# Inverse roots by Ln and Exp on ScalarE, and the first projections between the token tiles of a one-step decoder trunk

## Chip, core and metric

The kernel runs on one core of a Trainium2 chip, as one program with one launch. A core has TensorE (matrix products into eight PSUM banks), VectorE, ScalarE, GpSimd (POOL in the profile) and SyncE (SP, whose queue issues most transfers), each with its own stream of instructions, which wait for one another by semaphores. The metric is the time of one execution on the device in microseconds, lower is better.

## What is computed

One step of a decoder trunk with one layer, in float32, for 512 prompt tokens and 8 sample tokens of width 1024:

```
h = rms_norm(x);  p = h @ w_in                       # 2560 columns: 14 chunks of 128 for RWKV-7, 6 for attention
kk = k * k_k per head; kk = kk / max(sqrt(sum(kk * kk)), 1e-12)
y  = [ RWKV-7 delta rule over tokens, group norm, gate | window attention with sinks ] @ w_out
x += y
x += cross_attention(rms_norm(x), memory keys and values)     # 256 memory rows, themselves rms-normed
x += top-2 of 32 experts(rms_norm(x))
return rms_norm(x), new states and caches
```

with `rms_norm(x) = x * rsqrt(mean(x * x) + 1e-5) * gain` and the group norm `(y - mean) * rsqrt(var + 64e-5)` per head.

## The kernel before

Tokens lie in five tiles: four of 128 prompt tokens and one of the 8 sample tokens (520 columns in all once they are transposed). A tile's 1024 features are turned by eight transposes on TensorE into two PSUM banks ("xT", L989 to L997); VectorE multiplies each bank by the gain and writes it to `hA` (`first_gained`, L2111). The rows aren't normed ahead of the first products: chunks 12 to 15 of the projection (`RAW_CHUNKS`) are made from the unnormed rows and multiplied by the inverse norm after (L2143); for the other chunks GpSimd scales `hA` first (L873).

The order of the front is written out by hand in `FRONT_ORDER`, and every engine walks the same list. `("proj", j)` is chunk j of `w_in`: two halves of 260 columns, eight products each (`project`, L1020), which ScalarE copies out of PSUM (L1822). `("rstd", 0)` spreads the inverse norms over the partitions, `("par", 0)` turns small parameters, `("rows", 0)` norms the memory rows, `("mT", 0)`, `("mem", 0)` transpose and project them, `("lora", 0)` are the low-rank products. Then, for the four chunks c of the keys: `("pre", c)` prepares key squares and bonus products on VectorE, `("sums", c)` sums them per head on TensorE (`norm_k` and `bonus`, two halves each) and evacuates, and `("post", c)` on VectorE makes the RWKV operands (`after_sums`, L2185).

PSUM banks are given out in one list (`bank_plan`): entry n of the list uses bank n mod 8, and TensorE may fill it only when the entry eight places before has been emptied (`reuse`, L593). So the order of the list sets which late emptying holds up which product. For instance the first half of chunk 3 reuses the bank of the first bonus half of key chunk 0, which VectorE empties in L2196.

Each inverse norm takes two engines. ScalarE sums the squares of a row (Square with an accumulator) and takes the square root with 1/n as its scale and epsilon as its bias (L1808 for the token rows, L1813 for the memory rows, L1995 for the two later norms, L2084 for the last). VectorE takes the reciprocal (L2103, L2108, L2488, L2712) and multiplies. The key norms are 128 by 520 elements per chunk: ScalarE takes the root out of PSUM (L1859), VectorE the maximum with 1e-12 (L2191), the reciprocal (L2192) and the product (L2193), and then empties the bonus banks (L2196). The group norm has a root on ScalarE (L1980) and a reciprocal on VectorE (L2435, step "rinv" of `RECUR_ORDER`). ScalarE's table loads are placed automatically ahead of a function whose table isn't loaded; on ScalarE the exponentials of the decays (L1862 to L1865) follow the roots of each key chunk.

On SP's queue the first transfers are, in order: token tile 0, the identity, the gain, tiles 1, 2 and 3, the sample rows, the first half of the weights of chunks 12 to 15 (the columns of chunks 12 and 13, 1 MB, L669), their second half (L670), then small rows and parameters, the tables, the memory rows and further weights.

ScalarE's stream begins with the norms of the five token tiles and of the two memory tiles; it comes to the first copy of a projection after those.

After the front come the recurrence over chunks of 64 tokens with the window attention between its steps (`RECUR_ORDER`), the output projection, the cross attention and the router (`CROSS_ORDER`), 32 expert blocks, and the last norm (`final_rows`, L2708), whose rows are stored tile by tile.

Of the kernel before, what the change touches and what calls it, by code (L numbers as in the profile page):

```python
# [10 lines left out]
ALU = mybir.AluOpType  # L11
# [3 lines left out]
P = 128  # L15
D = 1024
# [3 lines left out]
NT = SEQ + NS  # L20
# [14 lines left out]
L2_EPS = 1e-12  # L35
# [22 lines left out]
FRONT_ORDER = [("proj", 12), ("rstd", 0), ("par", 0), ("proj", 13), ("rows", 0), ("proj", 14), ("lora_in", 0), ("proj", 15), ("mT", 0), ("lora", 0), ("mem", 0),  # L58
# [15 lines left out]
for _t in range(1, TILES - 1):  # L74
# [41 lines left out]

def tile_rows(t):
    return P if t < TILES else NS
# [12 lines left out]
def bank_plan():  # L131

    g = []
    for t in range(TILES + 1):
        g += [(("xT", t, i), "v") for i in range(2)]
    for what, n in FRONT_ORDER:
        if what == "proj":
            g += [(("proj", n, s), "a") for s in range(2)]
# [19 lines left out]
    for what, t, n in RECUR_ORDER:  # L158
# [7 lines left out]
        else:  # L166
# [22 lines left out]
                  "rinv": [],  # L189
# [36 lines left out]
def small_kernel(nc, A, O):  # L226
# [13 lines left out]
    with ExitStack() as ctx:  # L240
        def sem(name):
            return ctx.enter_context(nc.semaphore(name))
# [258 lines left out]
        s_ms = sem("token_norms_inverted")  # L501
# [13 lines left out]
        s_cs = sem("decay_sums_ready")  # L515
        s_ep = sem("decay_factors_ready")
# [11 lines left out]
        s_dev = sem("y_deviations_ready")  # L528
# [124 lines left out]
        def _(sp):  # L653
# [11 lines left out]
            for t in range(1, TILES):  # L665
# [303 lines left out]
        def _(pe):  # L969
# [18 lines left out]
            pe.wait_ge(s_first, 16)  # L988
            for t in range(TILES + 1):  # L989
# [19 lines left out]
            def norms_spread():  # L1009

                pe.wait_ge(s_ms, TILES + 1)
# [8 lines left out]
            def project(j, halves=(0, 1)):  # L1020
# [9 lines left out]
                for s in halves:  # L1030
                    o = reuse(pe, ("proj", j, s))
                    for k in range(KD):
                        mm(o[:, 0:HALF], w[:, k, (j % 4) * P:(j % 4 + 1) * P], hA[:, k, s * HALF:(s + 1) * HALF],
                           k == 0, k == KD - 1)
                    close()
# [85 lines left out]
            done(pe, ("xT", 4, 1))  # L1121
            for what, n in FRONT_ORDER:
                if what == "proj":
                    project(n)
# [669 lines left out]
        def _(act):  # L1794
# [6 lines left out]

            act.wait_ge(s_eps, 1)
            for t in range(TILES + 1):
# [4 lines left out]
                act.activation(ms, ms, ACT.Sqrt, scale=1.0 / D, bias=small[0:R, 41:42]).then_inc(s_sq, 1)  # L1808
            act.wait_ge(s_mem, 16)
            for t in range(2):  # L1810
                ms = small[:, 5 + t:6 + t]
                link(act.activation(junk, memX[:, t, :], ACT.Square, accum_out=ms))
                act.activation(ms, ms, ACT.Sqrt, scale=1.0 / D, bias=small[:, 41:42]).then_inc(s_sq, 1)  # L1813
# [5 lines left out]
            def projected(key, o):  # L1819
                _, j, s = key  # L1820
                dst = PR[:, j, 1 + s * HALF:1 + (s + 1) * HALF] if j < RW else SQ[:, j - RW, s * HALF:(s + 1) * HALF]
                return act.copy(dst, o[:, 0:HALF])  # L1822
# [18 lines left out]

            for what, n in FRONT_ORDER:
                if what == "proj":
                    from_psum([("proj", n, s) for s in range(2)], projected)
# [9 lines left out]
                elif what == "mem":  # L1854
                    from_psum([(key, t) for key in ("mk", "mv", "mkT") for t in range(2)], memory)
                elif what == "sums":
# [3 lines left out]
                                                            o[:, 0:HALF], ACT.Sqrt))  # L1860
# [40 lines left out]
            for what, t, n in RECUR_ORDER:  # L1901
# [75 lines left out]
                elif what == "rstd":  # L1977
                    lo, hi = GROUPS[t]
                    done(act, ("var", hi - 1))
                    act.activation(rs[:, lo:hi, :], rs[:, lo:hi, :], ACT.Sqrt, scale=1.0 / HD,  # L1980
                                   bias=small[:, 40:41]).then_inc(s_dev, 1)
# [8 lines left out]
            def row_norm(key, t):  # L1990
# [4 lines left out]
                act.activation(ms, ms, ACT.Sqrt, scale=1.0 / D, bias=small[0:R, 41:42]).then_inc(s_sq2, 1)  # L1995
# [51 lines left out]
            act.activation(ee, ee, ACT.Exp).then_inc(s_exp2, 1)  # L2047
            bG, bA, bY = [banks[2], banks[6]], banks[3], [banks[4], banks[5]]
# [21 lines left out]
            with act.Else():  # L2070
                act.wait_ge(s_pY, NE)
            combined = 0
            for t in FINAL_ORDER:
# [10 lines left out]
                act.activation(ms, ms, ACT.Sqrt, scale=1.0 / D, bias=small[0:R, 41:42]).then_inc(s_sq3, 1)  # L2084

        @block.vector
        def _(dve):
# [9 lines left out]
            link(dve.memset(small[:, 40:41], GN_EPS))  # L2097
            dve.memset(small[:, 41:42], EPS).then_inc(s_eps, 1)
            def norm_inverted(t):
                R = tile_rows(t)  # L2100
                dve.wait_ge(s_sq, t + 1)
                ms = small[0:R, t:t + 1]
                dve.reciprocal(ms, ms).then_inc(s_ms, 1)  # L2103

            def memory_rows(t):
                dve.wait_ge(s_sq, 6 + t)
                ms = small[:, 5 + t:6 + t]
                link(dve.reciprocal(ms, ms))  # L2108
# [14 lines left out]
            for t in range(TILES + 1):  # L2123
                norm_inverted(t)
# [60 lines left out]
            def after_sums(c):  # L2185
# [600 lines left out]
```

## Time and profile before

| | |
|---|---|
| median of three runs | 734.71 us (734.16 to 734.82) |
| the profiled execution | 733.37 us, span 731.4 us, so 1.97 us around the span |
| mean granted clock of TensorE | 0.952 |
| TensorE products, share of the span | 661.3 us, 90% |
| VectorE, ScalarE, GpSimd | 362.8 us, 224.0 us, 108.1 us |

The span goes from the first to the last instruction of the program in one profiled execution. The views used below are the page with busy time by engine, busy time by stretch with the granted clock, the list of waits, the timeline of an engine, the chain of work that ended last, and the transfers of a tensor with the time from issue to landing. Durations of TensorE are modelled, since its products are pipelined. The names show memory, not tensors: nearly all of SBUF is one region, `arena`, so that lines tell more than names; L973 is every product and L977 every transpose outside the experts.

### The profile page before, as it was taken

The numbers are of one execution on the slowest core, as the hardware profiler recorded it, in microseconds if no ns is written. First come the engines' busy times: TensorE is split into PE (matmuls) and PEld (weight loads), VectorE is DVE, ScalarE is ACT, GpSimd is POOL, SyncE is SP. The second block draws the span as 40 slices with busy tenths as digits, with TensorE's granted clock in tenths as the row PEclk, the third lists the DMA queues.
The fourth block names the chain that finished last, engine by engine and source line by source line (L and its number), as shares of the span: only waits on it lengthen the run. The fifth ranks groups of instructions, "written<-read, shape, count | busy, mean of one in ns | idle before, by whom it ended". The sixth has DMA issues, their size and how long they took to land.

```text
span 731.4 us, 15784 instructions
## 1 busy us (share of the span) xinstructions
PE 661.3 (90%) x6732; PEld 490.2 (67%) x6732; DVE 362.8 (50%) x774; ACT 224.0 (31%) x568; POOL 108.1 (15%) x138
## 2 busy tenths in 40 slices
PE   6999999899988989897899999999988899999933
PEld 6874788788877877787755447875545577777711
DVE  3430026999227888775642241457766622222217
ACT  5250113333514443356322011424312022222224
POOL 0040000000065950000000000000000233433210
PEclk9999999999999999987799999999899999999966
DMA  8933305000110010024033803334669699999635
GB/s 272 362 116 114 116 1 172 1 0 1 53 53 33 4 61 5 4 68 174 8 116 81 334 0 116 126 84 138 230 238 391 244 378 409 405 406 404 253 146 224
DMA packets 44698, 115.98 MB, mean 159 GB/s; under 512 B 10339, under 2 KB 14877, under 8 KB 43324
## 3 DMA queue, kind: packets, MB, share of 16 engines
q1 hardware_dynamic: 39172, 104.30, 38.9%
q0 software_dynamic: 4864, 8.53, 3.2%
q10 hardware_dynamic: 592, 2.13, 0.7%
q8 instruction: 54, 0.88, 0.5%
q14 instruction: 16, 0.13, 0.0%
HBM read 107.98 MB, written 16.25 MB: 170 GB/s over the span
## 4 chain that ended last, share of the span: by engine, by line
PE 73%; DVE 20%; issue 2%; ACT 2%; DMA 2%; SPq 0%; POOLq 0%; ACTq 0%; DVEq 0%
PE bank L973 51%; PE bank L1717 8%; PE bank L977 6%; PE bank L1731 4%; PE bank L1703 3%; DVE arena L2192 1%; DVE arena L2357 1%; PE bank L1725 1%; DVE arena L2389 1%; DMA arena<-pair_d 1%; DVE arena L2251 1%; DVE arena L2278 1%; DMA arena<-in_x_prompt 1%; DVE arena L2713 1%; ACT arena L2024 1%
## 5 line engine op out<-in xcount | busy, mean ns | idle before, releaser
L973 PE MATMUL bank<-arena 64*64 64x64 f32 (+11 forms) x4932 | 493.0, 304 | 43.9 <-DMA arena<-pair_d 10.6
L973 PEld LDWEIGHTS bank<-arena 64*64 64x64 f32 (+4 forms) x4932 | 356.0, 157 | 170.2 <-issue 104.7
L1717 PEld LDWEIGHTS bank<-arena 128*64 128x64 f32 x1024 | 57.1, 135 | 19.8 <-issue 19.8
L977 PE MATMUL bank<-arena 128*128 128x128 f32 (+4 forms) x392 | 55.2, 293 | 11.2 <-DMA arena<-in_tables 4.7
L928 POOL DMA_INDIRECT arena<-hn_d,arena x16 | 16.7, 1046 | 328.5 <-DVE arena L2649 308.5
L977 PEld LDWEIGHTS bank<-arena 128*128 128x128 f32 (+4 forms) x392 | 48.8, 162 | 22.9 <-issue 6.7
L1717 PE MATMUL bank<-arena 128*64 128x128 f32 x1024 | 62.0, 272 | 0.2 <-DVE arena L2673 0.2
L2673 DVE TENSOR_TENSOR arena<-bank,arena 128x512 f32<-128x512 f32 x32 | 22.0, 692 | 53.1 <-PE bank L1703 53.1
L1822 ACT COPY arena<-bank 128x260 f32<-128x260 f32 x40 | 14.8, 376 | 102.2 <-PE bank L973 102.2
L932 POOL DMA_INDIRECT pair_d<-arena x32 | 31.8, 993 | 60.5 <-ACT arena L2058 51.4
L1731 PE MATMUL bank<-arena 128*64 128x512 f32 x128 | 34.6, 618 | 0.9 <-ACT arena L2054 0.9
L2058 ACT COPY arena<-bank 128x512 f32<-128x512 f32 x32 | 18.8, 586 | 45.3 <-PE bank L1731 45.3
L1994 ACT ACTIVATE arena<-arena 128x1024 f32<-128x1024 f32 (+1 forms) x10 | 10.6, 1056 | 67.9 <-DVE arena L2481 49.3
L2148 DVE COPY arena<-arena 128x9 f32<-128x9 f32 x14 | 2.4, 172 | 58.2 <-ACT arena L1822 57.9
L2481 DVE TENSOR_TENSOR arena<-arena,bank 128x512 f32<-128x512 f32 x14 | 9.5, 686 | 40.8 <-PE bank L973 40.8
L881 POOL TENSOR_TENSOR arena<-arena 128x256 f32<-128x256 f32 x8 | 4.9, 618 | 152.5 <-PE bank L973 152.5
L2684 DVE TENSOR_TENSOR arena<-arena,bank 128x64 f32<-128x64 f32 x32 | 7.1, 222 | 39.3 <-ACT arena L2052 39.3
L1703 PE MATMUL bank<-arena 128*128 128x128 f32 x128 | 22.4, 299 | 0.1
L2389 DVE TENSOR_TENSOR arena<-arena,bank 64x256 f32<-64x256 f32 x40 | 16.8, 420 | 9.0 <-PE bank L973 8.3
L2054 ACT COPY arena<-bank 128x64 f32<-128x64 f32 x32 | 6.8, 213 | 42.7 <-PE bank L1725 42.7
L1703 PEld LDWEIGHTS bank<-arena 128*128 128x128 f32 x128 | 16.7, 194 | 2.7 <-DMA arena<-hn_d,arena 0.5
L2547 DVE TENSOR_REDUCE arena<-bank 128x2 f32<-128x512 f32 x8 | 5.5, 691 | 24.3 <-PE bank L973 24.2
(262 smaller groups left out, 583.1 us busy)
## 6 DMA issues: line engine op xcount, KB each, us to landing
arena<-in_w_exp_gate SPq DMA_DIRECT2D x32, 512.0 KB, 11.8
arena<-in_w_exp_up SPq DMA_DIRECT2D x32, 512.0 KB, 13.7
arena<-in_w_exp_down SPq DMA_DIRECT2D x32, 512.0 KB, 14.1
arena<-in_w_in SPq DMA_DIRECT2D x4, 2048.0 KB, 8.8
arena<-in_x_prompt SPq DMA_DIRECT2D x8, 512.0 KB, 5.8
arena<-in_w_out SPq DMA_DIRECT2D x2, 2048.0 KB, 8.2
arena<-in_cache_mem_k SPq DMA_DIRECT2D x8, 512.0 KB, 7.9
arena<-in_cache_mem_v SPq DMA_DIRECT2D x8, 512.0 KB, 3.9
```

The costliest lines, as they stand in the source:

```text
L928: pool.indirect_dma_start(dst, None, hn_d, bass.IndirectOffsetOnAxis(rows.bitcast(U32), 0), bounds_check=NT - 1, oob_is_err=False).then_in ...
L932: pool.indirect_dma_start(half_rows, bass.IndirectOffsetOnAxis(rows.bitcast(U32), 0), src, None, bounds_check=2 * PAIRS_E - 1, oob_is_err= ...
L973: last[0] = pe.matmul(out, lhsT, rhs, start=start, stop=stop, skip_group_check=True)
L977: last[0] = pe.transpose(out, in_, ident[0:n, 0:n])
L1703: ins = pe.transpose(bX[(2 * p + i) % 3][:, k * P:(k + 1) * P], xk[:, 4 * i + k, :], ident)
L1717: ins = pe.matmul(o[BS * g:BS * g + BS, 0:2 * BS].rearrange("p (a f) -> p a f", a=2), rows[:, k, :], w[:, 0:2, lo:lo + BS], start=k == 0, ...
L1731: ins = pe.matmul(bY[b % 2][BS * n:BS * n + BS, :], actT, wdn[b % NW][:, n * 512:(n + 1) * 512], start=True, stop=True, skip_group_check=True)
L1822: return act.copy(dst, o[:, 0:HALF])
L1994: link(act.activation(junk[0:R, :], x[0:R, t, :], ACT.Square, accum_out=ms))
L2058: act.copy(yb[b % NB3], bY[b % 2][:, :]).then_inc(s_ay, 1)
L2389: ins = tt(Xj[n % 2][64 - b:128 - b, :, :], Xj[1 - n % 2][b:b + 64, :, :], part[64 - b:128 - b], ALU.add)
L2673: tt(xTe[p % 2][:, 4 * i:4 * i + 4, :], bX[n % 3][:, :].rearrange("p (k n) -> p k n", k=4), g, ALU.mult) \
```

## The change

Two things are done. All inverse roots become `exp(-0.5 * ln(v / n + eps))` on ScalarE alone, which calls five table loads by hand; VectorE's reciprocals of roots and the step "rinv" go away. The key norm becomes Relu of (sum - 1e-24) out of PSUM, then Ln with a bias of 1e-24, then Exp, and VectorE empties the bonus banks before it waits for it. And the start gets an order of its own: token tiles 0 and 1 are turned, then the first 256 columns of chunk 12 are projected, tile 2 is turned, the first 256 columns of chunk 13 are projected, tile 3 and the sample rows are turned, and the other 264 columns of chunk 12 follow; the first half of the first weights is loaded ahead of tiles 2 and 3. ScalarE makes the norms of the memory rows behind the copies of chunk 13. The diff, cut:

```diff
+START_ORDER = (("xT", 0), ("xT", 1), ("proj", 12, 0), ("xT", 2), ("proj", 13, 0), ("xT", 3), ("xT", 4), ("proj", 12, 1))
-FRONT_ORDER = [("proj", 12), ("rstd", 0), ("par", 0), ("proj", 13), ("rows", 0), ("proj", 14), ...
+FRONT_ORDER = [("rstd", 0), ("par", 0), ("proj", 13), ("rows", 0), ("proj", 14), ...
+def halves_left(j):
+    return [s for s in range(2) if ("proj", j, s) not in START_ORDER]
+def half_of(j, s):
+    middle = 2 * P if j in RAW_CHUNKS[:2] else HALF
+    return slice(0, middle) if s == 0 else slice(middle, NT)
...
+            sp.dma_start(x[:, 1, :], A["x_prompt"][0, P:2 * P, :]).then_inc(s_x[1], 16)
+            _, s, src, k = loads[0]
+            sp.dma_start(weights(("w_in", 3))[:, :, 0:2 * P], src[:, :, 0:2 * P]).then_inc(s_wfirst, 16)
+            for t in range(2, TILES):
                 sp.dma_start(x[:, t, :], A["x_prompt"][0, t * P:(t + 1) * P, :]).then_inc(s_x[t], 16)
             sp.dma_start(x[0:NS, 4, :], A["x_sample"][:, 0, :]).then_inc(s_x[4], 16)
-            _, s, src, k = loads[0]
-            sp.dma_start(weights(("w_in", 3))[:, :, 0:2 * P], src[:, :, 0:2 * P]).then_inc(s_wfirst, 16)
             sp.dma_start(weights(("w_in", 3))[:, :, 2 * P:], src[:, :, 2 * P:]).then_inc(s_w[s], 16)
...
-            done(pe, ("xT", 4, 1))
+            for what, n, *half in START_ORDER:
+                if what == "xT":
+                    tokens_turned(n)
+                else:
+                    done(pe, ("xT", 1 if half[0] == 0 else 4, 1))
+                    project(n, half)
...
+            def inverse_root(v, n, eps):
+                link(act.activation(v, v, ACT.Ln, scale=1.0 / n, bias=eps))
+                return act.activation(v, v, ACT.Exp, scale=-0.5)
+            act.preload_act_table_set("natural_log_exp_and_others")
...
-                act.activation(ms, ms, ACT.Sqrt, scale=1.0 / D, bias=small[0:R, 41:42]).then_inc(s_sq, 1)
+                inverse_root(ms, D, small[0:R, 41:42]).then_inc(s_sq, 1)
...
+            from_psum([key for key in START_ORDER if key[0] == "proj"], projected)
...
+                elif what == "rows":
+                    act.wait_ge(s_mem, 16)
+                    for t in range(2):
+                        ms = small[:, 5 + t:6 + t]
+                        link(act.activation(junk, memX[:, t, :], ACT.Square, accum_out=ms))
+                        inverse_root(ms, D, small[:, 41:42]).then_inc(s_sq, 1)
+                    act.preload_act_table_set("sigmoid_and_others")
...
                 elif what == "sums":
                     from_psum([("norm_k", n, s) for s in range(2)],
-                                                            o[:, 0:HALF], ACT.Sqrt))
+                                                            o[:, 0:HALF], ACT.Relu, bias=small[:, 44:45]))
+                    done(act, ("norm_k", n, 1))
+                    link(act.activation(sq[n % 2], sq[n % 2], ACT.Ln, bias=small[:, 45:46]))
+                    act.activation(sq[n % 2], sq[n % 2], ACT.Exp, scale=-0.5).then_inc(s_nrm, 1)
...
-                done(dve, ("norm_k", c, 1))
-                link(ts(norm, norm, L2_EPS, None, ALU.max))
-                link(dve.reciprocal(norm, norm))
-                link(tt(kk, kk, norm, ALU.mult))
                 for s in range(2):
                     o = filled(dve, ("bonus", c, s))
                     dve.tensor_copy(yT[:, c, s * HALF:(s + 1) * HALF], o[:, 0:HALF]).then_inc(evac["v"], 1)
+                dve.wait_ge(s_nrm, c + 1)
+                link(tt(kk, kk, norm, ALU.mult))
+                done(dve, ("bonus", c, 1))
                 link(tt(b, kk, aa[:, c, :], ALU.mult))
```

Three more table loads by hand stand behind the memory projections (Ln and Exp), ahead of the experts (Silu) and ahead of the last norm (Ln and Exp). The waits for the token norms go to ScalarE's counter `s_sq` instead of VectorE's.

## Rows read from the trace of the kernel before

**Rows 1.** The page: busy time, share of the span and instructions.

```profile
PE 661.3 (90%) x6732; PEld 490.2 (67%) x6732; DVE 362.8 (50%) x774; ACT 224.0 (31%) x568; POOL 108.1 (15%) x138
```

**Rows 2.** Busy time of each engine from 122 to 168 us, granted clock.

```profile
122.00:168.00 46.00, 43.83 (x192) 36.97 (x191) 44.63 (x70) 18.67 (x33) 0.00 (x0) 0.96 0.00 0
```

**Rows 3.** Waits of TensorE from 119 to 215 us: total, times, longest.

```profile
PE bank L973 <- DVE arena L2196: 2.2, 2, 1.9
```

**Rows 4.** ScalarE's timeline, 119 to 215 us: start, duration, engine, line.

```profile
122.34 0.38 ACT L1822 COPY arena<-bank 128x260 f32<-128x260 f32 x1 [3.13 <-PE bank L973]
122.73 1.28 ACT L1859 ACT_TABLE_LOAD   x1
124.02 0.67 ACT L1859 ACTIVATE arena<-bank 128x260 f32<-128x260 f32 x2
...
127.60 0.38 ACT L1822 COPY arena<-bank 128x260 f32<-128x260 f32 x1 [0.34 <-PE bank L973]
131.10 0.38 ACT L1822 COPY arena<-bank 128x260 f32<-128x260 f32 x1 [3.13 <-PE bank L973]
...
140.22 0.38 ACT L1822 COPY arena<-bank 128x260 f32<-128x260 f32 x1 [4.20 <-PE bank L973]
...
166.53 0.38 ACT L1822 COPY arena<-bank 128x260 f32<-128x260 f32 x1 [3.13 <-PE bank L973]
...
172.26 0.38 ACT L1822 COPY arena<-bank 128x260 f32<-128x260 f32 x1 [0.82 <-PE bank L973]
```

**Rows 5.** Busy time and granted clock behind the longer wait.

```profile
135.40:138.80 3.40, 3.40 (x10) 2.64 (x9) 3.30 (x10) 0.62 (x2) 0.00 (x0) 0.50 0.00 0
```

**Rows 6.** The chain that ended last, 0 to 48 us: start, duration, what.

```profile
7.38 6.32 PE bank L977 x32
...
13.96 8.49 PE bank L973 x42
...
23.60 21.24 PE bank L973 x96
```

**Rows 7.** Transfers: tile 1, tile 2, first half of the weights; issue, then landing.

```profile
L666 SPq DMA_DIRECT2D arena<-in_x_prompt x1: 432/432/432, 2.1 to 2.1; - x1
...
DMA to landing us min/median/max: 5.2/5.2/5.2
...
L666 SPq DMA_DIRECT2D arena<-in_x_prompt x1: 432/432/432, 2.6 to 2.6; - x1
...
DMA to landing us min/median/max: 6.4/6.4/6.4
...
L669 SPq DMA_DIRECT2D arena<-in_w_in x1: 670/670/670, 3.9 to 3.9; - x1
...
DMA to landing us min/median/max: 9.7/9.7/9.7
```

**Rows 8.** VectorE's timeline, 0 to 30 us: products that empty tile 1.

```profile
8.53 0.69 DVE L2116 TENSOR_TENSOR arena<-bank,arena 128x512 f32<-128x512 f32 x1 [1.10 <-PE bank L977]
9.38 0.69 DVE L2116 TENSOR_TENSOR arena<-bank,arena 128x512 f32<-128x512 f32 x1 [0.16 <-PE bank L977]
```

**Rows 9.** The chain, 395 to 582 us: eight transposes.

```profile
424.45 0.87 PE bank L977 x8
```

**Rows 10.** VectorE's timeline, 119 to 215 us: first reciprocal and bonus copies.

```profile
130.01 3.40 DVE L2192 RECIPROCAL arena<-arena 128x520 f32<-128x520 f32 x1
...
134.18 0.76 DVE L2196 COPY arena<-bank 128x260 f32<-128x260 f32 x2
```

**Rows 11.** ScalarE's timeline, 0 to 130 us: a function of 520 columns.

```profile
41.50 0.64 ACT L1850 ACTIVATE arena<-arena 128x520 f32<-128x520 f32 x1
```

**Rows 12.** The chain, 690 to 732 us: root and reciprocal of the last tile.

```profile
726.56 0.30 ACT arena L2084
...
726.89 0.17 DVE arena L2712
```

**Rows 13.** The chain, 395 to 582 us: a tile's output product.

```profile
410.71 13.74 PE bank L973 x32
```

More of the change, by code:

```diff
@@ L133, in bank_plan @@
     g = []
-    for t in range(TILES + 1):
-        g += [(("xT", t, i), "v") for i in range(2)]
+    for what, n, *half in START_ORDER:
+        g += [(("xT", n, i), "v") for i in range(2)] if what == "xT" else [(("proj", n, half[0]), "a")]
     for what, n in FRONT_ORDER:
         if what == "proj":
-            g += [(("proj", n, s), "a") for s in range(2)]
+            g += [(("proj", n, s), "a") for s in halves_left(n)]
         elif what == "rstd":
@@ L985, in kept_busy, with tokens_turned @@
                     mm(o[:, :], ident, arena[:, at["swamask"]:at["swamask"] + 512])
-            pe.wait_ge(s_first, 16)
-            for t in range(TILES + 1):
+            def tokens_turned(t):
                 R = tile_rows(t)
@@ L1119, in turned_by_token @@
                 by_token(0, 0)
-            done(pe, ("xT", 4, 1))
+            pe.wait_ge(s_first, 16)
+            for what, n, *half in START_ORDER:
+                if what == "xT":
[3 more added lines that the diff above has]
+                    project(n, half)
             for what, n in FRONT_ORDER:
                 if what == "proj":
-                    project(n)
+                    project(n, halves_left(n))
                 elif what == "rstd":
@@ L1820, in projected @@
                 _, j, s = key
-                dst = PR[:, j, 1 + s * HALF:1 + (s + 1) * HALF] if j < RW else SQ[:, j - RW, s * HALF:(s + 1) * HALF]
-                return act.copy(dst, o[:, 0:HALF])
+                cols = half_of(j, s)
+                dst = PR[:, j, 1 + cols.start:1 + cols.stop] if j < RW else SQ[:, j - RW, cols]
+                return act.copy(dst, o[:, 0:cols.stop - cols.start])
             def lora_sigmoid(key, o):
@@ L1840, in rows_by_token @@
                     act.copy(tokXs[t % 2][i], o[:, :]).then_inc(evac["a"], 1)
+            from_psum([key for key in START_ORDER if key[0] == "proj"], projected)
             for what, n in FRONT_ORDER:
                 if what == "proj":
[L1844 removed]
+                    from_psum([("proj", n, s) for s in halves_left(n)], projected)
+                elif what == "rows":
[5 more added lines that the diff above has]
+                    act.preload_act_table_set("sigmoid_and_others")
                 elif what == "last":
@@ L1979, in _ @@
                     done(act, ("var", hi - 1))
-                    act.activation(rs[:, lo:hi, :], rs[:, lo:hi, :], ACT.Sqrt, scale=1.0 / HD,
-                                   bias=small[:, 40:41]).then_inc(s_dev, 1)
+                    inverse_root(rs[:, lo:hi, :], HD, small[:, 40:41]).then_inc(s_rs, 1)
                 elif what == "wkvT":
@@ L1994, in row_norm @@
                 link(act.activation(junk[0:R, :], x[0:R, t, :], ACT.Square, accum_out=ms))
-                act.activation(ms, ms, ACT.Sqrt, scale=1.0 / D, bias=small[0:R, 41:42]).then_inc(s_sq2, 1)
+                inverse_root(ms, D, small[0:R, 41:42]).then_inc(s_sq2, 1)
             def rows_written(t):
@@ L2083, in _ @@
                 link(act.activation(junk[0:R, :], x[0:R, t, :], ACT.Square, accum_out=ms))
-                act.activation(ms, ms, ACT.Sqrt, scale=1.0 / D, bias=small[0:R, 41:42]).then_inc(s_sq3, 1)
+                inverse_root(ms, D, small[0:R, 41:42]).then_inc(s_sq3, 1)
         @block.vector
@@ L2097, in _ @@
             link(dve.memset(small[:, 40:41], GN_EPS))
+            link(dve.memset(small[:, 44:45], -L2_EPS2))
+            link(dve.memset(small[:, 45:46], L2_EPS2))
             dve.memset(small[:, 41:42], EPS).then_inc(s_eps, 1)
[L2099 to L2103, printed above, removed]
             def memory_rows(t):
@@ L2432, in _ @@
                         yT[:, 0:4, ts_], ALU.mult, ALU.add).then_inc(evac["v"], 1)
-                elif what == "rinv":
-                    dve.wait_ge(s_dev, t + 1)
-                    dve.reciprocal(rs[:, GROUPS[t][0]:GROUPS[t][1], :], rs[:, GROUPS[t][0]:GROUPS[t][1], :]) \
-                        .then_inc(s_rs, 1)
                 elif what == "rb":
```

27 lines of the change are left out of this document (9 added, 18 removed), and 4 rows, old and new, of the table RECUR_ORDER.

## Prediction

> **What bounds the kernel now.** I read the page first. TensorE is busy for 90% of the span, VectorE for half, ScalarE for a third [rows 1]. So a saving on VectorE or ScalarE is worth something only where TensorE waits for it, and the change, which mostly moves work off VectorE and takes table loads off ScalarE, has to be priced at TensorE's waits.
>
> The busy time by stretch comes next. Between 122 and 168 us VectorE is busy for 44.63 of 46 us: here alone it is close to setting the pace [rows 2]. The list of waits of that stretch says what TensorE loses to it: two waits on line 2196, 2.2 us in all, 1.9 in one piece [rows 3]. Line 2196 is the copy of the bonus sums out of a bank that the next projection needs. It stands behind the reciprocal of line 2192.
>
> How much that wait really costs is better read from ScalarE's timeline, because ScalarE empties each half chunk as soon as TensorE has filled it. From one emptying to the next, with one group of head sums between them, takes 127.60 - 122.34 = 5.26 us where nothing is late. Around the first wait it takes 140.22 - 131.10 = 9.12 us, around the second 172.26 - 166.53 = 5.73 us [rows 4]. The losses are 3.86 and 0.47, together 4.33 us, twice what the list of waits names. The granted clock explains the rest: right behind the longer wait it is 0.50 for 3.4 us, the lower of its two levels (1.2 instead of 2.4 GHz), so 1.7 us of work are lost after the wait has ended [rows 5].
>
> The start is the other place. The chain is TensorE without a break: transposes from 7.38, projections from 13.96 [rows 6]. Tile 2 lands at 2.6 + 6.4 = 9.0 us [rows 7] and TensorE reaches it at about 9.1 (below); the 32 transposes from 7.38 on, tiles 1 to 3 and the sample rows, run as one piece. So neither tile 2 nor tile 3 is waited for. One more thing must be read off durations. The clock column claims 1.00 from the start, but four transposes take 9.38 - 8.53 = 0.85 us here [rows 8], while eight take 0.87 us later [rows 9]. So TensorE begins at 1.2 GHz; the first chunk's projection, in the stretch from 13.96, already runs at 2.4 GHz.
>
> **The change, part by part.**
>
> *Reciprocals of the key norms.* Removed per chunk: one maximum and one reciprocal of 3.40 us [rows 10]. Four chunks, three of them inside the tight stretch, so VectorE's 44.6 us there fall to below 35. Besides, the bonus copies now stand ahead of the norm. The bonus copies of chunk 0, from 134.18 on behind the reciprocal, move to where the reciprocal stood, 130.0 [rows 10]; the wait of 1.9 us ended with the first of them, at 134.5, so TensorE began to want it at about 132.7, later than it now comes. The second wait goes with it, as VectorE is by then two reciprocals ahead, 6.8 us. Gain 4.33. Bounds: 2.2, if the low clock had another cause, to 4.33. I take 4.33: the low stretch begins right behind the wait.
>
> The added wait is VectorE's on the exponential. Queued behind it are the rest of that chunk's operands and the next mixing step, and TensorE needs neither before the head sums of chunk 2, six half chunks of 131.10 - 127.60 = 3.5 us on [rows 4]. ScalarE's part is Relu in place of Sqrt, then Ln and Exp of 520 columns, bounded by the sigmoid of 520 columns, 0.64 us each [rows 11], against two table loads of 1.28 that fall away per chunk. The square root of chunk 0 began at 124.02 behind its load [rows 4]; Exp ends by 124.02 + 0.67 + 2 x 0.64 = 126.0, and VectorE comes at 130. Hidden, with 4 us to spare.
>
> *Table loads.* All automatic loads go, five written ones come. None lay on the chain: they sit between what TensorE gives ScalarE, as the two of 1.28 us behind 122.34 do [rows 4]. Nothing gained. If that cover were gone a load would cost its 1.28 us.
>
> *Row norms elsewhere.* Each loses a reciprocal on VectorE (0.17) and gains one Exp of the size of the Sqrt (0.30) on ScalarE; where the chain passes through both, 0.14 us worse. In the last tile it does [rows 12]. The three reciprocals before it on VectorE's chain give at most 3 x 0.17 back, the head groups' and router's share is as small. I put -0.2 for all (bounds -0.5 and +0.3). Around the output projection the norms lie behind products of 13.7 us [rows 13].
>
> *The start order.* The first half of the weights moves ahead of tiles 2 and 3 on SP's queue; these two, the sample rows and nothing else are issued later. Between the landings of tile 2 (9.0) and of the weights' first half (3.9 + 9.7 = 13.6) 1.5 MB arrived, so 3.0 us per MB [rows 7]. Behind tile 1 (2.1 + 5.2 = 7.3) the 1 MB then lands at 10.4, tile 2 at 11.9, tile 3 at 13.4 (0.5 MB each). TensorE ends tile 1 at 7.38 + 2 x 0.85 = 9.1 [rows 6, 8] and now waits for the weights until 10.4: 1.3 us that were not there, to do work that could have been tile 2. Not under 1.0, since the first half chunk also needs VectorE's last product of tile 1, which ends at 9.38 + 0.69 = 10.1 [rows 8].
>
> Then the clock. In the kernel before, the unbroken run that ends at 2.4 GHz begins at 7.38; now it begins at 10.4. I let the rise follow it, 3.0 us later. Of these 1.3 are waiting, so 1.7 us more of work run at half rate: 0.85. The start loses 1.3 + 0.85 = 2.2 us. Bounds: 0.5 (wait 1.0, rise at the same time, so that the wait takes the place of slow work) and 3.7 (rise another 3.0 later). I take 2.2; no row shows projections at the low level here, and a dense projection should do no less than transposes did.
>
> The Trainium skill (DMA: Bandwidth & Descriptors, Bandwidth) gives about 358 GB/s for one core's loads; by it, an estimate, the 1 MB takes 2.9 us instead of 3.0 to 3.1 and the start loses 0.1 to 0.2 less. The sum goes by the rows.
>
> Later in the front nothing else moves on the chain: ScalarE's memory norms now stand behind chunk 13, but TensorE works through to 44.84 [rows 6] before it transposes those rows. Tile 2 and 3 are there before the first half chunk ends (10.4 + at least 3.5 us).
>
> *Sum.* -4.33 + 2.2 - 0.2 = -2.3 us. Against the profiled execution, 733.37 (span 731.4 and 1.97 around it), that is 731.1. The median of the runs shown lies 1.34 above the profiled one, so I predict 734.71 - 2.3 = 732.4.
>
> **The rivals.** *Early rise.* Projections lift the clock sooner than transposes do, and it rises when it rose before. The wait then replaces slow work: 1.3 - 0.65 = 0.65 at the start, in all -3.9, 730.8. For it: the new work in that stretch is denser. Against: transposes alone lifted the clock ahead of 13.96 [rows 6].
> The Trainium skill (TensorE: Matmul & The Clock Gate, Part 4) says that transposes do not count as busy in the way matmuls do, which would make this rival; the trace disagrees in that the clock rose here behind transposes only.
>
> *The clock takes it back.* The half-rate stretch after the old wait is not saved but falls somewhere else, since all later work shifts by some microseconds against whatever sets the clock. Then only 2.2 of the 4.33 are won: -2.2 + 2.2 - 0.2, 734.5, no change. For it: the mean granted clock in the stretch is 0.96 and other stretches are low too. Against: in this stretch the engine is then never idle.
>
> *Late weights, the slow side.* The first half of the weights shares the transfer engines with all that is queued behind it, tiles 2 and 3 and the weights' second half, so that all 3 MB land together, at 7.3 + 3 x 3.0 = 16.3. TensorE waits 7.2 us and loses 8.05 at the start: +3.5, 738.2. It decides from a landing at 12.8 on, where the start costs the 4.5 us that the rest gives. Against: the transfers landed in the order of issue, spaced by their size [rows 7].
>
> *The wait stays.* VectorE, still busy for three quarters of the stretch, is late with the bonus copies all the same. The start is paid and nothing won: +2.0, 736.7. Against it stand the 2.7 us between 130.0 and 132.7, and more at each later chunk.
>
> **How the numbers follow.** Chances: forecast 0.47, early rise 0.15, clock takes it back 0.20, late weights 0.07, wait stays 0.06, the rest mixtures. Alone the forecast reaches from 731.2 to 733.6. The range that leaves out two in ten goes from early rise past the no-change case: 730.2 to 735.4. What a measurement can tell from no change is 0.2%, 1.5 us: below 733.2 is faster, above 736.2 slower. Most of the forecast and all of early rise are faster, the clock case is the same, late weights and the staying wait slower: 0.60, 0.28, 0.12.
>
> **What would show it.** Right: no wait on line 2196's copy and 5.26 us between the emptyings in all four groups; a granted clock of 1.00 through the middle; a new wait of 1.0 to 1.5 us of TensorE for in_w_in at about 9 us; four transposes at 0.85 us up to there, the first half chunk of 12 longer than 3.5 us; the projection of chunk 14 some 2 us later than before, and 212 us reached some 2 us earlier. Wrong: weights landing after 12, no rise of the clock by 17 us, or a wait of VectorE on ScalarE's Exp that TensorE feels.

## The result, and the profile after

The changed kernel takes 728.92 us (median of 14 runs, 725.74 to 733.84), the kernel before 733.39 us (14 runs, 729.96 to 740.41). The ratio is 0.9944, with a 95% interval of 0.9916 to 0.9971: 4.1 us faster, between 2.1 and 6.2. Timed again it was 729.23 against 734.16 us, ratio 0.9929 (0.9903 to 0.9956). The forecast had the sign, but said 2.3 us, and its 732.4 lies above what was measured; 728.92 is below the lower end of its range, 730.2.

Executions of one and the same kernel differ by 8 to 10 us here, so a single trace may mislead. The first trace of the changed kernel is of the slowest of its 14 executions, 733.84 us. Its page begins:

```profile
span 732.0 us, 15772 instructions
PE 664.2 (91%) x6732; PEld 491.8 (67%) x6732; DVE 344.4 (47%) x744; ACT 213.4 (29%) x583; POOL 107.9 (15%) x138
```

VectorE lost 18.4 us of work against [rows 1] and ScalarE 10.6. TensorE is busy for 2.9 us more.

**The middle.** Busy time from 122 to 168 us in the changed kernel (stretch, length, then TensorE, weight loads, VectorE, ScalarE, GpSimd, then the granted clock):

```profile
122.00:168.00 46.00, 46.00 (x211) 39.66 (x210) 42.70 (x84) 16.25 (x36) 0.00 (x0) 1.00 0.01 3
```

TensorE is now busy without a gap, at the clock 1.00 throughout, where [rows 2] has 43.83 and 0.96. VectorE is busy for 42.70 us of the stretch, not for under 35 as forecast: it gets through 84 instructions there instead of 70, so work from behind fills the time that the reciprocals leave. The emptyings on ScalarE, which gave the loss in [rows 4], now stand like this (the line is 1841):

```profile
125.71 0.38 ACT L1841 COPY arena<-bank 128x260 f32<-128x260 f32 x1 [3.13 <-PE bank L984]
130.97 0.38 ACT L1841 COPY arena<-bank 128x260 f32<-128x260 f32 x1 [1.34 <-PE bank L984]
134.48 0.38 ACT L1841 COPY arena<-bank 128x260 f32<-128x260 f32 x1 [3.13 <-PE bank L984]
139.74 0.38 ACT L1841 COPY arena<-bank 128x260 f32<-128x260 f32 x1 [1.33 <-PE bank L984]
...
166.05 0.38 ACT L1841 COPY arena<-bank 128x260 f32<-128x260 f32 x1 [3.13 <-PE bank L984]
171.31 0.38 ACT L1841 COPY arena<-bank 128x260 f32<-128x260 f32 x1 [1.34 <-PE bank L984]
```

The steps across a group of head sums are 5.26 us (130.97 - 125.71, 139.74 - 134.48, 171.31 - 166.05), and 5.27 in the group cut here: the spacing that the prediction called undisturbed. The inverse norm itself, on ScalarE and then on VectorE, in the same trace:

```profile
126.15 0.92 ACT L1887 ACTIVATE arena<-bank,arena 128x260 f32<-128x260 f32 x2
127.10 0.73 ACT L1890 ACTIVATE arena<-arena 128x520 f32<-128x520 f32 x1
127.86 0.64 ACT L1891 ACTIVATE arena<-arena 128x520 f32<-128x520 f32 x1
```

```profile
132.93 0.76 DVE L2217 COPY arena<-bank 128x260 f32<-128x260 f32 x2
133.60 0.69 DVE L2219 TENSOR_TENSOR arena<-arena 128x520 f32<-128x520 f32 x1
```

Relu (two halves), Ln and Exp end at 128.50; VectorE wants the result at 133.60. The added wait is never felt: VectorE's waits from 119 to 215 us name none on Exp.

**The start.** TensorE's timeline from 0 to 32 us in the changed kernel (start, duration, operation, in brackets the idle time before it and what ended it):

```profile
4.88 1.97 PE L988 MATMUL bank<-arena 128*128 128x128 f32 x8 [4.88 <-DMA arena<-in_tables]
7.08 1.97 PE L988 MATMUL bank<-arena 128*128 128x128 f32 x8 [0.22 <-DMA arena<-in_x_prompt]
11.10 6.68 PE L984 MATMUL bank<-arena 128*128 128x256 f32 x16 [2.05 <-DMA arena<-in_w_in]
17.62 1.04 PE L988 MATMUL bank<-arena 128*128 128x128 f32 x8
18.49 3.62 PE L984 MATMUL bank<-arena 128*128 128x256 f32 x16
```

The first half of chunk 12 takes 6.68 us, the first half of chunk 13, the same work, 3.62. So nearly all of the first runs at the lower level; the clock rises near its end, at about 17.2 us. The weights' first half was issued at 2.57 and landed 8.39 us later, at 10.96; the forecast had 10.4.

For the comparison of many traces I use four marks on ScalarE's timeline: its first emptying for the memory products, the first copy of the samples' rows behind the last key chunk, the first copy of the recurrence, and its first function (Silu) for the experts. From the first to the second mark lies the middle, from the third to the fourth everything between the front and the experts.

| trace | memory products at, us | middle, us | recurrence to first expert, us | span, us |
|---|---|---|---|---|
| before, three traces | 47.29, 48.85, 46.66 | 143.00, 142.99, 143.00 | 367.44, 367.46, 368.27 | 731.4, 733.0, 731.4 |
| changed, first trace | 50.67 | 138.67 | 369.42 | 732.0 |

The middle is 4.33 us shorter. The start is 3.38 us longer than in the first trace of before.

### The profile page after: what moved, and what is told of

It reads as the page before. It is cut to its first block, busy times and chain, and to the rows that moved or that the text cites. A ratio compares the mean times of both kernels' runs of the same rounds, so it can differ in the third digit from the quotient of the medians.

```text
span 732.0 us, 15772 instructions
## 1 busy us (share of the span) xinstructions
PE 664.2 (91%) x6732; PEld 491.8 (67%) x6732; DVE 344.4 (47%) x744; ACT 213.4 (29%) x583; POOL 107.9 (15%) x138
## 4 chain that ended last, share of the span: by engine, by line
PE 80%; DVE 12%; ACT 3%; issue 2%; DMA 2%; SPq 0%; POOLq 0%; ACTq 0%; DVEq 0%
PE bank L984 58%; PE bank L1734 8%; PE bank L988 6%; PE bank L1748 4%; PE bank L1720 3%; DVE arena L2381 1%; DVE arena L2413 1%; PE bank L1742 1%; DMA arena<-in_w_in 1%; DVE arena L2275 1%; DMA arena<-pair_d 1%; DVE arena L2302 1%; ACT arena L2054 1%; ACT arena L1948 1%; DVE arena L2293 1%
## 5 line engine op out<-in xcount | busy, mean ns | idle before, releaser
L984 PE MATMUL bank<-arena 64*64 64x64 f32 (+12 forms) x4932 | 497.5, 307 | 42.1 <-DMA arena<-pair_d 10.0
L1841 ACT COPY arena<-bank 128x260 f32<-128x260 f32 (+2 forms) x40 | 15.0, 376 | 113.2 <-PE bank L984 113.2
L2024 ACT ACTIVATE arena<-arena 128x1024 f32<-128x1024 f32 (+1 forms) x10 | 10.6, 1055 | 69.7 <-DVE arena L2501 49.6
L2413 DVE TENSOR_TENSOR arena<-arena,bank 64x256 f32<-64x256 f32 x40 | 16.8, 420 | 10.2 <-PE bank L984 9.5
L1928 ACT ACTIVATE arena<-arena 128x256 f32<-128x256 f32 (+2 forms) x33 | 15.4, 469 | 7.1 <-DVE arena L2279 7.0
```

Source lines behind the costliest of these rows:

```text
L984: last[0] = pe.matmul(out, lhsT, rhs, start=start, stop=stop, skip_group_check=True)
L1841: return act.copy(dst, o[:, 0:cols.stop - cols.start])
L1928: ins = act.activation(sm[:, h, 0:W], sm[:, h, 0:W], ACT.Exp, bias=stat[0:rows, 8 + h:9 + h], accum_out=stat[0:rows, 16 + h:17 + h])
L2413: ins = tt(Xj[n % 2][64 - b:128 - b, :, :], Xj[1 - n % 2][b:b + 64, :, :], part[64 - b:128 - b], ALU.add)
```

## The experiments

All times are medians, and each ratio is to the runs of the kernel before on the same chip (734.16, 735.19 and 734.42 us in the three timed sets).

**The change once more.** No edit.

> The changed kernel once more, with a second profile, because one trace shows only one execution. Three theories are compared in this call. P: the steps have the sizes of the profile of the changed kernel (start +3.4 us, middle -4.3, rest -0.2), so the sum is about -1 us and the -4 us measured is scatter between executions. E: in most executions the clock rises at the start about when it did before, so the start costs about 0.7 us and the sum is -3.9. R: the inverse roots save 2 to 3 us more in places that were not priced. Here P expects -1, E and R -4 against the kernel before; in the trace P expects the first half chunk of 12 again at about 6.7 us, E at 4 to 5.5 us.

Measured: 729.23 us, ratio 0.9929 (0.9903 to 0.9956), so the gain is real and P's -1 us is out. But the profiled execution, at 732.83 us, looked like the first: memory products at 49.87, middle 138.68, 369.15 us from the recurrence to the first expert, and 6.53 us for the first half chunk of 12, which is P's reading and not E's 4 to 5.5.

**The inverse roots alone**, with the order, the loads and the halves of 260 columns of the old start (the memory rows' norms stay behind the copies of chunk 13; the diff is cut):

```diff
-START_ORDER = (("xT", 0), ("xT", 1), ("proj", 12, 0), ("xT", 2), ("proj", 13, 0), ("xT", 3), ("xT", 4), ("proj", 12, 1))
+START_ORDER = (("xT", 0), ("xT", 1), ("xT", 2), ("xT", 3), ("xT", 4), ("proj", 12, 0), ("proj", 12, 1))
```

> The inverse roots by Ln and Exp with the start as it was before (all five tiles turned first, weights behind the tiles, halves of 260). P and E: -4.5 us (4.33 of the middle and 0.2 elsewhere). R: -6 to -7.5 us.

> The same kernel as roots_only, once more. N: -5. R: -6.5 to -7.

Measured: 727.35 and 726.78 us, ratio 0.9907 (0.9878 to 0.9936) both times, so -6.8 us (from -9.0 to -4.7). The 4.5 of the forecast lies just outside. Middle 138.67 in both traces; memory products at 48.72 and 46.98.

**The start alone**, on the kernel before, with its roots and reciprocals.

> The new start order with the roots and reciprocals of before (the roots of the memory rows stay behind the copies of chunk 13, since the copies have to come first). P: +3.4 us. E: +0.7 us. R: +2.2 to +3.4 us.

Measured: 735.67 us, ratio 1.0018 (0.9997 to 1.0038): +1.3 us, between -0.2 and +2.8. Memory products at 50.39; the middle is 143.01 us, as before.

**The bonus copies first**, and nothing else:

```diff
-                done(dve, ("norm_k", c, 1))
-                link(ts(norm, norm, L2_EPS, None, ALU.max))
-                link(dve.reciprocal(norm, norm))
-                link(tt(kk, kk, norm, ALU.mult))
                 for s in range(2):
                     o = filled(dve, ("bonus", c, s))
                     dve.tensor_copy(yT[:, c, s * HALF:(s + 1) * HALF], o[:, 0:HALF]).then_inc(evac["v"], 1)
+                done(dve, ("norm_k", c, 1))
+                link(ts(norm, norm, L2_EPS, None, ALU.max))
+                link(dve.reciprocal(norm, norm))
+                link(tt(kk, kk, norm, ALU.mult))
+                done(dve, ("bonus", c, 1))
```

> The kernel before with one edit: VectorE empties the bonus banks before it takes maximum, reciprocal and product of the key norm. All of Sqrt and reciprocal stay. P and E: -4.3 us, since the wait on the bank was all that the roots cost. R: -4.3 too, but then less than roots alone by 2 to 3 us. If a reciprocal of 3.4 us per chunk binds elsewhere too: -2 or less, with another wait of TensorE in the middle.

> The same kernel as bonus_copies_first, once more, since the first time it won 4.1 us by the medians where the inverse roots with the old start won 6.8. N: the 2.7 us between them is scatter between executions, and both come to about -5 here. R: it is real, -4 here against -6.5 to -7.

Measured: 730.07 and 728.59 us, ratios 0.9953 (0.9925 to 0.9981) and 0.9916 (0.9892 to 0.9940), so -3.5 and -6.2 us. The middle is 138.67 us in both traces, to the hundredth what the whole change reaches, with every reciprocal still there. VectorE's timeline shows why that is enough (first chunk, and the end of the front):

```profile
129.28 0.76 DVE L2192 COPY arena<-bank 128x260 f32<-128x260 f32 x2
129.95 0.42 DVE L2194 TENSOR_SCALAR arena<-arena 128x520 f32<-128x520 f32 x1
130.41 3.40 DVE L2195 RECIPROCAL arena<-arena 128x520 f32<-128x520 f32 x1
...
190.59 2.53 DVE L2243 TENSOR_TENSOR arena<-arena 128x520 f32<-128x520 f32 x4 [5.50 <-ACT arena L1874]
```

The reciprocal of 3.40 us now stands behind the copies that TensorE waits for, and at the end of the front VectorE has 5.5 us to spare. TensorE's list of waits from 119 to 190 us is empty.

**Only the key norms put back** (on roots_only: table loads for Sqrt and then for Ln and Exp in each chunk, maximum, reciprocal and product on VectorE, the bonus copies ahead of them).

> roots_only with the key norms (and they alone) back at Sqrt, maximum and reciprocal, with the bonus copies still ahead of them. The middle is -4.3 either way. If the key norms carry what roots_only had over bonus_copies_first: -4.2. If the group norm and the row norms carry it: -6.8. N: -5 like the two others.

Measured: 730.77 us, ratio 0.9924 (0.9893 to 0.9955), -5.6 us: between the two readings, it tells neither apart. Middle 138.66.

**The change without its Ln and Exp**: the new start and the bonus copies first.

> start_only with the bonus copies first, so the whole change less its Ln and Exp. If the start costs what start_only showed (+1.5) and the copies give 4.3: -2.8. If Ln and Exp give nothing more than the copies: the same as the change, -4.5 to -5. If the start costs what its profiles show (+3.1): -1.2.

Measured: 730.53 us, ratio 0.9941 (0.9911 to 0.9970), -4.3 us, close to the change itself (0.9929 and 0.9944). Its trace has the first half chunk of 12 at 5.34 us and the memory products at 48.97. What Ln and Exp give beyond the order of the copies cannot be seen in that pair; in roots_only against bonus_copies_first it is 0.6 to 3.3 us, within the intervals. It was put at 0.2. The granted clock of each execution narrows this to an estimate: within the timed sets an execution is on average 4.9 us shorter for each 0.01 more of granted clock. Brought to one clock, 0.953, by that slope, the means of bonus_copies_first are 729.5 and 729.9 us in its two sets and those of roots_only 728.9 and 728.3. Each mean is good to 0.3 to 0.6 us. By this estimate most of the gap between the two sets of bonus_copies_first was the clock, and about 1 us is left for Ln and Exp.

**TensorE kept busy at the start.** Products of a tile of zeros, four ahead of the identity and four behind tile 1 (tile 2 in the kernel with the old start); the results are overwritten:

```diff
+            def warmed(n):
+                for _ in range(n):
+                    mm(banks[7][:, 0:256], SQ[:, 5, 0:P], SQ[:, 5, P:3 * P])
+            pe.wait_ge(s_zero, 1)
+            warmed(4)
             pe.wait_ge(s_first, 16)
...
                     tokens_turned(n)
+                    if n == 1:
+                        warmed(4)
...
+            dve.memset(SQ[:, 5, 0:3 * P], 0.0).then_inc(s_zero, 1)
```

> The changed kernel with TensorE given products of zeros while it waits at the start: four of 256 columns before the identity lands and four between tile 1 and the first weights; they write a bank that is used later, so only the start differs. If the start of the change costs a late rise of the clock, as forecast: the first half chunk of 12 takes 3.5 us instead of 6.6, the memory products start at about 47.5 instead of 49 to 50.7, and the time is 1.5 to 3 us below the change. If the slow first products are slow for another reason (the weights still landing): they stay above 6 us and nothing is won.

Measured: 727.09 us, ratio 0.9907 (0.9880 to 0.9935). By the ratios that is 1.6 us below the change timed again (0.9929); the intervals overlap. TensorE's timeline settles the question:

```profile
1.30 3.60 PE L985 MATMUL bank<-arena 128*128 128x256 f32 x8 [1.30 <-DVE arena L2138]
4.73 1.14 PE L989 MATMUL bank<-arena 128*128 128x128 f32 x8
...
10.67 3.69 PE L985 MATMUL bank<-arena 128*128 128x256 f32 x16 [0.48 <-DMA arena<-in_w_in]
```

Eight transposes of tile 0 take 1.14 us instead of 1.97, and the first half chunk 3.69 instead of 6.68. The memory products start at 47.28 instead of 50.67. So the slow products were slow by the clock alone, and that is nearly the whole price of the new start: without it the mark stands at 47.28, where the old start has it too (46.66 to 48.85 in eight traces), wait for the weights included.

> roots_only with the same products of zeros, four before the identity lands and four behind tile 2. The projections wait for the weights at 13.7 either way, so little can be won: memory products at 46.6 to 47.0, and no second fall of the clock in the first projections (48.6 to 48.7 in two of the traces). Against roots_only -0.5 us on average; +0 to +1.7 if the wait for the weights that grows by it lets the clock fall.

Measured: 731.04 us, ratio 0.9943 (0.9920 to 0.9966), -4.2 us, where -0.5 against roots_only was expected; it came out 2.6 us behind it. The memory products start at 47.28, so there was nothing to win, and the slow first projections of three other traces (below) did not appear. Its twelve executions had a lower granted clock (median 0.951, against 0.956 and 0.954 in the two sets of roots_only). Its traced execution, at 728.30 us, shows no cause for that, so it stays open.

**More traces of the change and of the kernel before.** No edits.

> The changed kernel, one more trace. Its two profiled executions were at the top of its times. If what the prediction lacks lies at the start: memory products at 48 to 49 where the time is below 729. If it lies in the granted clock behind the front: memory products at 50 and the stretch from the recurrence to the first expert shorter than 368 us.

> The kernel before, one more trace, for the same question: its profiled execution was 1 us below its median. Memory products at 47.0 to 48.7, 143.0 us from there to the sample copies, and 367 to 371 us from the recurrence to the first expert.

> The changed kernel, a further trace. If the usual execution differs at the start: memory products at 48.5 to 49.3. If behind the front: memory products at 49.8 to 50.7 and at most 367 us from the recurrence to the first expert.

> The changed kernel, a fifth trace, with the same two readings: memory products at 48.5 to 49.3 (start), or at 49.8 to 50.7 with at most 367 us from the recurrence to the first expert (behind the front).

> The changed kernel, a sixth trace, with the same two readings: memory products at 48.5 to 49.3 (start), or at 49.8 to 50.7 with at most 367 us from the recurrence to the first expert (behind the front).

> The kernel before, a further trace: memory products at 47.0 to 48.9, 143.0 us in the middle, and 367 to 369 us from the recurrence to the first expert as in its two other traces, whatever the time is.

| trace | memory products at, us | middle, us | recurrence to first expert, us | time, us |
|---|---|---|---|---|
| change_look2 | 49.78 | 138.67 | 369.27 | 732.78 |
| change_look3 | 49.94 | 138.67 | 368.95 | 732.78 |
| change_look4 | 49.93 | 138.67 | 366.12 | 729.63 |
| change_look5 | 47.04 | 138.67 | 366.34 | 726.36 |
| before_look2 | 48.85 | 142.99 | 367.46 | 734.96 |
| before_look3 | 46.66 | 143.00 | 368.27 | 733.38 |

Four things can be read here. First, change_look5 has another start. TensorE's timeline:

```profile
4.99 3.64 PE L988 MATMUL bank<-arena 128*128 128x128 f32 x16 [4.99 <-DMA arena<-in_tables]
10.42 3.69 PE L984 MATMUL bank<-arena 128*128 128x256 f32 x16 [1.78 <-DMA arena<-in_w_in]
```

The kernel is the same, the wait for the weights (1.78 us) too, but the clock has risen behind the transposes, before the wait, and the first half chunk runs at 2.4 GHz. The new start then costs nothing: 47.04 is the level of the old start.

Second, change_look3 and change_look4 agree to 0.02 us at each mark from 49.9 us on and still at 309.7 us, at the end of the recurrence; at the end of the span 3.1 us lie between them. Busy time by stretch (the number after GpSimd's is the granted clock), change_look3:

```profile
390.00:545.00 155.00, 146.39 (x672) 90.83 (x673) 69.57 (x153) 32.57 (x89) 0.00 (x0) 0.96 0.45 158
545.00:584.00 39.00, 33.97 (x191) 19.80 (x191) 24.51 (x93) 3.58 (x8) 4.24 (x4) 0.87 0.79 294
```

and change_look4:

```profile
390.00:545.00 155.00, 146.67 (x700) 90.63 (x696) 71.72 (x158) 32.57 (x89) 0.00 (x0) 0.97 0.46 157
545.00:584.00 39.00, 34.08 (x216) 20.71 (x216) 23.73 (x92) 3.79 (x9) 4.25 (x5) 0.91 0.86 324
```

In the same time change_look4 gets more products done at a higher granted clock. Stretches at the low clock fall in different places in two executions of the same instructions.

Third, the middle of before_look3. Its wait on the copy of L2196, its busy time, and ScalarE's emptyings:

```profile
PE bank L973 <- DVE arena L2196: 3.6, 3, 1.9
```

```profile
122.00:168.00 46.00, 42.38 (x192) 35.67 (x191) 44.61 (x71) 19.98 (x36) 0.00 (x0) 1.00 0.00 0
```

```profile
130.47 0.38 ACT L1822 COPY arena<-bank 128x260 f32<-128x260 f32 x1 [3.13 <-PE bank L973]
137.90 0.38 ACT L1822 COPY arena<-bank 128x260 f32<-128x260 f32 x1 [2.51 <-PE bank L973]
...
148.42 0.38 ACT L1822 COPY arena<-bank 128x260 f32<-128x260 f32 x1 [3.13 <-PE bank L973]
154.36 0.38 ACT L1822 COPY arena<-bank 128x260 f32<-128x260 f32 x1 [1.03 <-PE bank L973]
...
164.88 0.38 ACT L1822 COPY arena<-bank 128x260 f32<-128x260 f32 x1 [3.13 <-PE bank L973]
171.63 0.38 ACT L1822 COPY arena<-bank 128x260 f32<-128x260 f32 x1 [1.83 <-PE bank L973]
```

Here the clock is 1.00 throughout; the waits are 3.6 us in three pieces instead of 2.2 in two; the losses are 7.43 - 5.26 = 2.17, 5.94 - 5.26 = 0.68 and 6.75 - 5.26 = 1.49, together 4.34. With and without the low clock the loss is the same. VectorE's copies of the bonus sums show why: first those of key chunks 1 and 2 in the first trace of before (chunk 0 stands in [rows 10]), then those of chunks 0, 1 and 2 in before_look3.

```profile
149.76 0.76 DVE L2196 COPY arena<-bank 128x260 f32<-128x260 f32 x2
167.03 0.76 DVE L2196 COPY arena<-bank 128x260 f32<-128x260 f32 x2
```

```profile
133.54 0.76 DVE L2196 COPY arena<-bank 128x260 f32<-128x260 f32 x2
149.13 0.76 DVE L2196 COPY arena<-bank 128x260 f32<-128x260 f32 x2
166.39 0.77 DVE L2196 COPY arena<-bank 128x260 f32<-128x260 f32 x2
```

Counted from the start of the memory products (47.29 and 46.66), they come at 86.89, 102.47 and 119.74 us in the one and at 86.88, 102.47 and 119.73 in the other, whatever TensorE's clock did.

A fourth reading concerns the start of the kernel before. In before_look3, VectorE's last products of the start, TensorE's first projections, and the issue and landing of the first half of the weights:

```profile
8.80 3.64 DVE L2116 TENSOR_TENSOR arena<-bank,arena 128x512 f32<-128x512 f32 x7 [0.16 <-PE bank L977]
```

```profile
13.36 8.46 PE L973 MATMUL bank<-arena 128*128 128x260 f32 x42 [1.15 <-DVE arena L2116]
```

```profile
L669 SPq DMA_DIRECT2D arena<-in_w_in x1: 671/671/671, 3.9 to 3.9; - x1
...
DMA to landing us min/median/max: 9.3/9.3/9.3
```

The wait of 1.15 us is put down to VectorE, but VectorE was done at 12.44; the weights landed at 13.27, and the projections start 0.09 us behind them. So they do in seven of the eight traces with the old start. The first trace of before, in which the weights land 0.3 us ahead of the projections, is the exception. In three of the eight (before_look2, roots_only, key_norms_as_before) the clock then falls once more: the 42 instructions take 10.14 us instead of 8.46, and the memory products start at 48.58 to 48.85 instead of 46.66 to 47.29.

## Why the prediction was wrong

**Right in size, wrong in reason: the middle.** The forecast was 4.33 us, and 4.33 us is what every trace shows that has the bonus copies first. But the step "The granted clock explains the rest ... so 1.7 us of work are lost after the wait has ended" failed. In before_look3 there is no low clock and the loss is still 4.34. VectorE's work for the first three key chunks sets the time at which the bonus banks come free, to 0.01 us the same with and without the low clock; what TensorE loses to the clock behind the first wait it does not have to wait at the next two copies. The list of waits of that trace names 3.6 us of the loss in three pieces; the other 0.7 it does not name. The rival "The clock takes it back" therefore had no ground in the middle, and the lower bound of 2.2 was a bound on the wrong thing. The bonus copies alone bring all of it; that the reciprocals are gone brings nothing more there. (Whether it would have been enough without the move of the copies, no run tried.) The sum took 4.33 and not 2.2 on the strength of the wrong reason, so that its size came out is in part luck; in part it is that the loss was read from the emptyings and not from the list of waits.

**One course where there are several: the start.** It was put at +2.2, with "I let the rise follow it, 3.0 us later" as the one course, and this step failed. In the first trace of the change the rise comes 4.6 us later than in the first trace of before (17.15 against 12.52 by the clock records), so that even the sign "no rise of the clock by 17 us" shows there; in four more it comes at 16.1 to 16.3. In these five the memory products start at 49.8 to 50.7, as in start_only (50.39). In new_start_bonus_copies_first the rise comes at 14.1 (48.97), and in change_look5 at 8.2, before the wait (47.04). The old start varies too: 46.66 to 48.85 in eight traces of kernels that have it, mean 47.64, and the 47.29 on which I built is one of the better. Against that mean the six traces of the change give 49.54 - 47.64 = +1.9, and the runs of the start alone +1.3 (-0.2 to +2.8); neither excludes 2.2. The wait was 1.05 to 2.05 us instead of 1.3, and the weights landed at 10.2 to 11.0 instead of 10.4. Nor was the wait all new: "1.3 us that were not there" holds for the one trace on which I built, while in the seven others of the eight with the old start TensorE is idle for 0.3 to 1.2 us until the same weights are there.

The rival "Early rise" came closest in time, at 730.8, but by luck: it lets projections lift the clock sooner than transposes do. In change_look5 the clock rose before the first projection, and in the five others the first half chunk ran at the low level nearly to its end.

**The under-sized term: the inverse roots.** With the old start they were worth 4.33 + 0.2 = 4.5 us in the forecast and measured 6.8 (4.7 to 9.0), twice. The middle is 4.33 of that in both traces. The rest was put at 0.2, taken from the single rows of reciprocal and Exp; by the estimate at one clock it is about 1 us, and where it arises no trace shows.

**Inexact in the sum: behind the front.** The sum held everything behind 212 us constant but for -0.2, which the scatter leaves unresolved. That stretch takes from 366.1 to 369.4 us in six executions of one kernel, by the granted clock, more than the whole effect forecast. It does not favour the change on average in the traces (368.2 against 367.7 in the three of before), but a single trace on either side could have shifted the sum by 3 us, and my range, drawn from the terms alone, left that out. The Trainium skill (TensorE: Matmul & The Clock Gate, Part 1) says that how many products run at the low clock at the start changes from run to run of the same kernel; change_look3, change_look4 and change_look5 agree, and extend it to the stretches behind 309 us. Its Part 4, which the prediction set aside, does not hold here: in change_look5 and in before_look3 (40 transposes in 7.36 us) the clock rose behind transposes alone.

**The base.** The median of the three runs shown, 734.71, lies 1.3 us above that of the 14 runs, 733.39. Of the 3.5 us by which 732.4 missed 728.92, 1.3 is that, and 2.2 is the difference, -2.3 against -4.5 by the medians (-4.1 by the ratio, whose interval, -6.2 to -2.1, still holds -2.3; that of the change timed again, -7.1 to -3.2, does not).

**What held.** No wait on the bonus copies, 5.26 to 5.27 us in all groups, the clock at 1.00 through the middle, a new wait for the weights at 9 us, transposes at half rate up to there, Exp done 5 us before VectorE wants it, 212 us reached earlier (by 0.95 us in the first trace, not 2).

**What stays open.** The six traced executions of the change have a mean of 731.4 us and the three of before 733.9: -2.5, the forecast. The timed runs give -4.1 and -5.2. The traced executions of the change are thus slower than its median, and they hold one early rise. The times and granted clocks of the timed runs fit a larger share (5 of the first 14 have a clock of at least 0.957, as only change_look5 has, at 0.958, among the six traces), but without their traces that is argued, not shown. Nor is it shown where Ln and Exp bring the 1 us of the estimate, or up to 2 as the ratios of roots_only would have it; no trace shows a stretch where they do.

The best of the versions is the change with the start of before (ratio 0.9907, twice); the change with products of zeros reaches the same ratio. Against the change itself (0.9929) neither is separated by the intervals.

## What to carry to other kernels

Where an engine has a chain of work ahead of a short copy that frees a bank, move the copy ahead first: it brought here the whole 4.33 us of the stretch in which the four reciprocals stood. Before a low clock behind a wait is added to its price, ask whether the waiting engine would only have waited longer at the next meeting. Where the clock's course differs from execution to execution, a forecast of 2 us from one trace needs several traces of the unchanged kernel beside it, and the scatter of the untouched stretches belongs in the range.

## What the runs showed of the hardware

- VectorE's reciprocal of 128 by 520 elements takes 3.40 us; Ln and Exp of the same on ScalarE take 0.73 and 0.64.
- Products of zeros lift TensorE's clock: with eight instructions of them from 1.30 us on, the transposes at 4.73 took 1.14 us per eight instead of 1.97.
- The same 16 transposes lifted the clock in one execution of the change (change_look5, 3.64 us for all) and not in the five others (1.97 us per eight, or 3.93 for all in change_look2); the gap between the two tiles was at most 0.63 us in any of them.
- Two executions of one kernel that agreed to 0.02 us from 50 to 309.7 us ended 3.1 us apart, with no other difference found than the granted clock.
